# Two convolution projections as one Strassen product, GpSimd's projection sums behind VectorE's merge, and idle products at two waits of TensorE

## The chip, the cores and the metric

One core of a Trainium2 chip runs the whole program. The metric is the device time of one launch in microseconds; the kernel before has 990.34 as the median of three runs (988.91 to 991.51). Its engines are TensorE (PE, and PEld for its weight loads), VectorE (DVE), ScalarE (ACT), GpSimd (POOL) and SyncE (SP), which issues all transfers.

## The reference

Two layers on 256 tokens of width 1024, float32. The part that the change touches:

```python
def short_conv_mixer(h_c, b_g, c_g, conv_w, w_out):
    u = c_g * h_c
    y = lax.conv_general_dilated(u, conv_w[:, None, :], ...)     # causal, 3 taps, each channel by itself
    return (b_g * y) @ w_out

def hybrid_layer(...):
    h = rms_norm(x, attn_norm)
    proj = h @ w_in                       # h_c, b_g, c_g (512 columns each), latents, q, k, v, gates (3 x 1024)
    ...
    merged = gates[:, :, 0] * y_a + gates[:, :, 1] * y_b + gates[:, :, 2] * y_c
    x = x + merged @ w_o
    h2 = rms_norm(x, ffn_norm)
    return x + hierarchical_moe(h2, ...)  # 32 experts, two for each token
```

y_b is a latent attention, y_c a stick-breaking attention. All weights, some 288 MB for both layers, come from HBM once.

## The kernel before, in words

**Order by hand.** The program gives each engine its own list of instructions, the same for both layers. A planner, make_plan (L171), numbers PE's products in order, gives each one of the eight PSUM banks (in turn, or by hand with place), and names the engine that reads it; a product's begin waits until the bank's former content has been read. unit_list (L286) is the order in which SP loads weight pieces of 1 MB (units). slots_of_units (L340) gives each the slot of the 14-slot ring, or in the expert stage one of the spare areas, that comes free first, and SP waits for the PE step that frees it (unit_end, L310). SP's list is strictly in order.

**A layer's stages on PE.** The turned x (turn_x, L1054), the v projection (natural, L1037), latents, q and k (blocks, L1024: for each 128 columns of weights, eight matmuls of 256 columns), the scores z, then hc, bg and cg by blocks (L1311), the turned latents (latT), the cumulative sums (cum). Then for each of three branches (0, 2, 1): the gates as a Strassen product (gate_product, L1111), and the branch's output product (branch_product, L1142). A Strassen product here takes seven products of half-size blocks (HALVES, in the order Y_ORDER = 0, 1, 2, 3, 4, 6, 5) for the eight of the plain way; the sums of weight blocks that it needs are made by GpSimd (POOL), and four sums of activation blocks once a layer. At the end of a layer's mixers merged is turned (mT 0 to 3), multiplied by w_o (projection, L1063, two column halves h of seven products k), interleaved with turned blocks of the new x (tr2) and the router's products (route). Then eight quads of four experts: gather, gate, up and down products, scatter.

**hc, bg, cg before.** PE makes each turned (channels on partitions), ScalarE copies hc and bg out of PSUM (copy_pair, L1740), VectorE multiplies hc by cg straight from PSUM (L2153) and runs the three taps (L2162 to L2171).

**VectorE at the z stage.** It makes -|z| (L2128, L2129), then the Newton step of the latents' norm (newton, L1845: six short dependent operations, lines 1849 to 1854), scales the latents, and after ScalarE's Exp and Ln adds and masks l0, l1, z0, z1 (L2139 to L2147).

**The tail of the mixers.** VectorE's gated_sums (L1958) merges four quarters: two operations each (merge, L1955 and L1956), and each quarter's signal lets PE turn it. VectorE's projection_sums (L2250) then makes the four activation sums of the w_o product (L2256, L2257, L2259, L2261). POOL meanwhile makes, for branch 1, the y sums (L887) and act sums (L893), then eight projection sums (projection_sum, L966, two operations each, instruction line 970), of which each product of w_o but three needs one:

```python
b11, b12, b21, b22 = wo_weights(l, 0)
r11, r12, r21, r22 = wo_weights(l, 1)
wait_unit(pool, "wo", l, 0)
projection_sum(1, b12, b12, b11)
wait_unit(pool, "wo", l, 1)
projection_sum(2, wo_t2[0], b22, b12)
```

**Idle products.** keep_awake (L1015) issues n matmuls of the identity with itself into a free bank and waits for them. It is used at the start (8), around the router (2 and 2) and twice before the transfers of the last quad's up weights (5 each, L1556 and L1561). The last quad's down product comes in three column parts (down_part, L1574; 512, 256 and 256 columns), each waiting for its own transfer.

## Time and profile before

| | |
|---|---|
| median of three runs | 990.34 us (988.91 to 991.51) |
| the profiled execution | 991.51 us |
| its span | 989.7 us |
| mean granted clock of PE | 0.976 |
| busy: PE, PEld | 911.8 us (92%), 553.4 us (56%) |
| busy: DVE, ACT, POOL | 389.8 us (39%), 230.0 us (23%), 290.8 us (29%) |
| moved from HBM | 286.90 MB read, 291 GB/s over the span |

How to read it: the times of rows are microseconds from the start of the span; a float32 matmul or turn stands as two records of PE, and the ends of PE's records are modelled, so what a stretch of PE costs is best read from start to start. The page cuts the span into 40 slices of 24.7 us. A granted clock of 1.00 is 2.4 GHz, 0.50 is 1.2 GHz. Projections (h, k) of w_o are at L1086, turns of merged at L1171, turned blocks at L1096, route blocks at L1106, the down products at L1199.

### The profile page before, as it was taken

The page shows a single profiled execution, that of the slowest core. Times are in us where ns is not written, and L with a number is a line of the kernel's source. Part 1 is how long each engine was busy: PE and PEld are TensorE (multiplying, and loading weights), DVE is VectorE, ACT ScalarE, POOL GpSimd, SP SyncE. Part 2 cuts the span into 40 slices and gives each one's busy share as a digit, 9 for nine tenths or more (in the row PEclk, how much of TensorE's full clock was granted, in tenths as well). Part 3 has the DMA queues.
Part 4 walks back from the last instruction along what each step waited for, and adds up shares of the span by engine and source line. Part 5 has one row for each costly group of instructions (what it writes and reads, how often), then busy time and mean ns, then how long its engine had stood idle before and what let it go on. Part 6 is the DMA issues. An engine that isn't in the chain of part 4 may idle for free.

```text
span 989.7 us, 14120 instructions
## 1 busy us (share of the span) xinstructions
PE 911.8 (92%) x5688; PEld 553.4 (56%) x5688; DVE 389.8 (39%) x720; ACT 230.0 (23%) x532; POOL 290.8 (29%) x256
## 2 busy tenths in 40 slices
PE   8999999999897998997899999999998989996785
PEld 4788645444674554544557885464547645444442
DVE  1415545683754122321140436367656442221013
ACT  3132042523231110111120501325231311111112
POOL 0221086698800000000001403866986000000000
PEclk9999999999999998999999999999999989998998
DMA  8962355467679999999999332545686799999995
GB/s 282 335 246 96 127 170 171 131 254 289 218 298 379 422 424 422 424 422 423 363 289 392 135 138 85 182 159 170 255 309 242 294 405 418 423 422 423 422 416 202
DMA packets 85906, 288.90 MB, mean 292 GB/s; under 512 B 17744, under 2 KB 23888, under 8 KB 63952
## 3 DMA queue, kind: packets, MB, share of 16 engines
q1 hardware_dynamic: 85840, 287.97, 75.9%
q8 instruction: 47, 0.77, 0.3%
q14 instruction: 19, 0.16, 0.0%
HBM read 286.90 MB, written 1.05 MB: 291 GB/s over the span
## 4 chain that ended last, share of the span: by engine, by line
PE 74%; DMA 12%; DVE 7%; issue 2%; SPq 2%; POOL 1%; ACT 1%; DVEq 0%; POOLq 0%; ACTq 0%
PE bank L1033 14%; PE bank L1126 13%; PE bank L1182 7%; DMA ring<-in_w_exp_down 6%; PE bank L1160 6%; DMA area<-in_w_exp_down 6%; PE bank L1049 5%; PE bank L1210 4%; PE bank L1199 4%; PE bank L1525 4%; PE bank L1086 4%; DVE area L2394 1%; SPq L839 1%; DVE ring L1955 1%; POOL ring L887 1%
## 5 line engine op out<-in xcount | busy, mean ns | idle before, releaser
L935 POOL TENSOR_TENSOR ring<-ring 128x512 f32<-128x512 f32 x96 | 129.2, 1378 | 167.7 <-PE bank L1126 101.5
L1033 PE MATMUL bank<-hT,ring 128*128 128x256 f32 x640 | 139.0, 379 | 0.0
L1033 PEld LDWEIGHTS bank<-hT,ring 128*128 128x128 f32 x640 | 121.4, 190 | 17.2 <-issue 0.6
L1182 PE MATMUL bank<-ring,area 128*32 128x256 f32 x1376 | 116.6, 390 | 12.3 <-DMA ring<-in_w_exp_up 12.1
L999 POOL TENSOR_TENSOR rope_t<-area 128x128 f32<-128x128 f32 x32 | 12.1, 399 | 345.3 <-PE bank L1550 297.5
L1126 PE MATMUL bank<-ring 128*128 128x512 f32 x192 | 83.8, 594 | 0.0
L1182 PEld LDWEIGHTS bank<-ring,area 128*32 128x32 f32 x1376 | 57.0, 112 | 41.9 <-issue 18.0
L1182 PE MATMUL bank<-area 128*32 128x256 f32 x512 | 69.6, 387 | 2.7 <-ACT area L1797 2.5
L1210 PE MATMUL bank<-area 128*128 128x512 f32 (+1 forms) x136 | 65.5, 621 | 5.7 <-DVE area L2405 5.7
L1199 PE MATMUL bank<-ring,area 128*32 128x512 f32 (+1 forms) x356 | 56.4, 603 | 15.1 <-DMA area<-in_w_exp_down 7.9
L1525 PEld LDWEIGHTS bank<-area 128*128 128x128 f32 x512 | 61.8, 198 | 10.3 <-issue 10.3
L1160 PE MATMUL bank<-ring,area 128*128 128x512 f32 x144 | 64.7, 594 | 0.9 <-POOL ring L887 0.9
L1525 PE MATMUL bank<-area 128*128 128x128 f32 x512 | 62.6, 282 | 1.8 <-issue 1.8
L1126 PE MATMUL bank<-ring,hT 128*128 128x512 f32 x144 | 63.8, 592 | 0.0
L2393 DVE TENSOR_SCALAR area<-area 128x256 f32<-128x256 f32 x16 | 4.7, 294 | 144.0 <-ACT area L1806 144.0
L1126 PEld LDWEIGHTS bank<-ring 128*128 128x128 f32 x192 | 36.1, 190 | 45.0 <-issue 44.5
L1049 PE MATMUL bank<-ring,area 128*128 128x416 f32 (+1 forms) x128 | 52.4, 567 | 0.0
L1797 ACT ACTIVATE area<-bank,gains 128x128 f32<-128x128 f32 x64 | 18.3, 369 | 138.8 <-PE bank L1525 138.8
L1199 PE MATMUL bank<-area 128*32 128x512 f32 (+1 forms) x156 | 43.4, 628 | 7.6 <-DVE area L2398 4.6
L1210 PEld LDWEIGHTS bank<-area 128*128 128x128 f32 x136 | 24.5, 199 | 45.0 <-issue 44.7
L1160 PEld LDWEIGHTS bank<-ring,area 128*128 128x128 f32 x144 | 26.9, 190 | 35.3 <-issue 34.1
L1126 PEld LDWEIGHTS bank<-ring,hT 128*128 128x128 f32 x144 | 27.0, 190 | 32.5 <-issue 32.5
(330 smaller groups left out, 1310.1 us busy)
## 6 DMA issues: line engine op xcount, KB each, us to landing
ring<-in_w_in SPq DMA_DIRECT2D x47, 1024.0 KB, 7.5
ring<-in_w_exp_up SPq DMA_DIRECT2D x44, 1024.0 KB, 16.2
ring<-in_w_exp_gate SPq DMA_DIRECT2D x38, 1024.0 KB, 18.9
ring<-in_w_exp_down SPq DMA_DIRECT2D x35, 1024.0 KB, 18.9
area<-in_w_exp_gate SPq DMA_DIRECT2D x19, 1024.0 KB, 12.1
area<-in_w_exp_down SPq DMA_DIRECT2D x14, 1024.0 KB, 24.8
ring<-in_w_o SPq DMA_DIRECT2D x8, 1024.0 KB, 5.2
area<-in_w_exp_up SPq DMA_DIRECT2D x7, 1024.0 KB, 18.9
```

The costliest lines, as they stand in the source:

```text
L935: last = nc.gpsimd.tensor_tensor(dst[:, cols], x[:, cols], y[:, cols], ALU.subtract)
L999: nc.gpsimd.tensor_tensor(PW[:, t, :, :], Pq[q % 2][:, t, :, :], comb[:, t, QE * q:QE * q + QE].unsqueeze(2).to_broadcast([P, QE, SLOTS]), ...
L1033: mm = pe.matmul(ps[:, b * T:(b + 1) * T], w[c // HC][:, c % HC, c0:c0 + P], hT[:, c, :], start=c == 0, stop=c == DC - 1)
L1049: mm = pe.matmul(ps[:, 0:w[0].shape[2]], hraw[:, c, t * P:(t + 1) * P], w[c // HC][:, c % HC, :], start=c == 0, stop=c == DC - 1)
L1086: mm = pe.matmul(ps[:, 0:WB], left[:, c, :], right[:, c, :], start=c == 0 and not onto, stop=c == HC - 1, skip_group_check=True)
L1126: mm = pe.matmul(ps[:, :], left[:, c, :], right[:, c, :], start=c == 0, stop=c == HC - 1)
L1160: mm = pe.matmul(ps[:, :], left[:, c, :], right[:, c, :], start=c == 0 and not onto, stop=c == 1, skip_group_check=True)
L1182: mm = pe.matmul(ps[mine, 0:FE], xe[:, c, mine], in_unit(name, l, QE * pr + e)[:, c, :], start=c == 0, stop=c == DC - 1, skip_group_check= ...
L1199: mm = pe.matmul(ps[e * SLOTS:(e + 1) * SLOTS, 0:width], aT[:, c, 1, e * SLOTS:(e + 1) * SLOTS], down_unit("ed", l, QE * pr + e)[:, c, c0: ...
L1210: mm = pe.matmul(bank[4 + j][:, at:at + width], sS[:, t * P:(t + 1) * P], yS[:, c0:c0 + width], start=False, stop=pr == QUADS - 1, skip_gr ...
L1525: mm = pe.matmul(ps[:, cc * P:(cc + 1) * P], xn[:, t, c * P:(c + 1) * P], Pq[pr % 2][:, t, :, :], start=t == 0, stop=t == TT - 1)
L1797: ins = act.activation(xe[:, c, :], B("gather", l, pr, 1)[:, cc * P:(cc + 1) * P], ACT.Copy, scale=gains[l][:, 1, c:c + 1])
```

## The change

- hc and cg become one Strassen product g with tokens on partitions: seven products of four matmuls of 512 columns. GpSimd makes four weight sums for it, into the weights' own slots and into gx; ScalarE copies products 1, 2, 4 and 6 to four rows of work space and VectorE adds 0, 3 and 5, multiplies the halves of cg and hc, and PE turns the result (uT), which ScalarE copies to hc. Products 3 and 5 use product 0's bank, product 4 uses product 2's.
- The order of the units, and with it the slots, changes: gs, gx, hc, cg, cg, hc, bg.
- GpSimd waits for the first product of VectorE (pair_ready) before its gate sums of the first branch.
- Projection sum 1 moves into GpSimd's sums of branch 1, ahead of the wait for y product 0; after sum 2 GpSimd waits for VectorE's last left sum (wo_sums), and the rest are reordered so that each comes in the order in which PE wants it.
- Idle products: 5 after the first tile's turns in layer 0, 8 before the last quad's down part 0 in both layers.

```diff
 def unit_list():
-        for name in ("vs", "lat", "qs", "ks", "hc", "bg", "cg"):
+        for name in ("vs", "lat", "qs", "ks"):
             units += [(name, l, h) for h in range(2)]
-        units += [("gs", l, 0), ("gx", l, 0), ("gb", l, 0), ("gq", l, 0)]
+        units += [("gs", l, 0), ("gx", l, 0)]
+        units += [("hc", l, 0), ("cg", l, 0), ("cg", l, 1), ("hc", l, 1), ("bg", l, 0), ("bg", l, 1)]
+        units += [("gb", l, 0), ("gq", l, 0)]
...
 # GpSimd, branch_sums of branch 1, after the act sums
+                if b == BRANCHES[2]:
+                    p11, p12, p21, p22 = wo_weights(l, 0)
+                    wait_unit(pool, "wo", l, 0)
+                    projection_sum(l, 1, p12, p12, p11)
                 wait_pe(pool, "y", l, b, 0)
...
 # GpSimd, ahead of the gate sums
+                wait_unit(pool, "hc", l, 0)
+                wait_unit(pool, "cg", l, 0)
+                pair_sum(1, b12, b12, b11)
+                wait_unit(pool, "cg", l, 1)
+                pair_sum(2, t2_unit(l), b22, b12)
+                wait_pe(pool, "g", l, 0)
+                pair_sum(3, b11, t2_unit(l), b11)
+                wait_pe(pool, "g", l, 1)
+                pair_sum(4, b21, t2_unit(l), b21)
+                pool.wait_ge(pair_ready, TT * l + 1)
+                wait_pe(pool, "g", l, 3)
...
 # GpSimd, the projection sums
                 wait_unit(pool, "wo", l, 1)
-                projection_sum(2, wo_t2[0], b22, b12)
+                projection_sum(l, 2, wo_t2[0], b22, b12)
+                pool.wait_ge(wo_sums, 3 * (l + 1))
+                wait_pe(pool, "wo", l, 0, 1)
+                projection_sum(l, 3, b21, wo_t2[0], b21)
+                wait_pe(pool, "wo", l, 0, 0)
+                projection_sum(l, 4, b11, wo_t2[0], b11)
                 wait_unit(pool, "wo", l, 2)
-                projection_sum(3, r12, r12, r11)
+                projection_sum(l, 5, r12, r12, r11)
...
 # TensorE
+            def pair_product(l, k):
+                ps = begin("g", l, k)
+                if k == 2:
+                    pe.wait_ge(act_sums, 4 * (l + 1))
...
+                    pe.wait_ge(pair_weight_sums, 4 * l + {2: 1, 3: 2, 5: 3, 6: 4}[k])
...
+                for c in range(HC):
+                    mm = pe.matmul(ps[:, :], left[:, c, :], right[:, c, :], start=c == 0 and not onto, stop=c == HC - 1,
+                                   skip_group_check=True)
...
                             turn_x(l, t, half)
+                        if t == 0:
+                            keep_awake(bank[7], AWAKE_LAST)
...
-                for name in ("hc", "bg", "cg"):
-                    for j in range(2):
-                        blocks(name, l, name, 0, (name, l, j), j)
+                for k in Y_ORDER:
+                    pair_product(l, k)
+                for j in range(2):
+                    blocks("bg", l, "bg", 0, ("bg", l, j), j)
+                for t in range(TT):
+                    pe.wait_ge(pair_ready, TT * l + t + 1)
+                    ps = begin("uT", l, t)
+                    for c in range(CB):
+                        mm = pe.transpose(ps[:, c * P:(c + 1) * P], pair_rows[2 * t][:, c * P:(c + 1) * P], ident[:])
+                    mm.then_inc(pe_done, 1)
...
+                        keep_awake(begin("down", l, pr, 0), AWAKE_FIRST)
                         down_part(0)
...
 # ScalarE
+                pair_copy(1, 0)
                 act.wait_ge(z_abs, l + 1)
                 act.activation(l0[:, :, :], l0[:, :, :], ACT.Exp)
                 link(act.activation(l1[:, :, :], l1[:, :, :], ACT.Exp))
+                pair_copy(2, 2)
...
-                copy_pair("hc", l, hc)
+                pair_copy(4, 1)
+                pair_copy(6, 3, -1.0)
                 copy_pair("bg", l, bg)
+                act.wait_ge(pair_ready, TT * l + TT)
...
 # VectorE
                 newton(3, [(0, 2, QR), (2, 4, KVR)])
+                wait_pe(dve, "g", l, 0)
+                wait_read(dve, "g", l, 1)
+                done(pair_add(0, 0), "g", l, 0)
...
+                wait_pe(dve, "g", l, 3)
+                wait_read(dve, "g", l, 4)
+                done(pair_add(3, 1), "g", l, 3)
+                so_far()
+                dve.tensor_tensor(pair_rows[0], pair_rows[0], pair_rows[1], ALU.mult).then_inc(pair_ready, 1)
                 keep = before[:, :].unsqueeze(1).to_broadcast([P, H, P])
...
+                pair_add(5, 2)
+                done(pair_add(5, 3), "g", l, 5)
+                so_far()
+                dve.tensor_tensor(pair_rows[2], pair_rows[2], pair_rows[3], ALU.mult).then_inc(pair_ready, 1)
```

## Rows read from the trace of the kernel before

**Rows 1.** The page: GB/s of 40 slices, then the chain's shares by engine.
```profile
GB/s 282 335 246 96 127 170 171 131 254 289 218 298 379 422 424 422 424 422 423 363 289 392 135 138 85 182 159 170 255 309 242 294 405 418 423 422 423 422 416 202
...
PE 74%; DMA 12%; DVE 7%; issue 2%; SPq 2%; POOL 1%; ACT 1%; DVEq 0%; POOLq 0%; ACTq 0%
```

**Rows 2.** Windows: busy by engine, then granted clock, DMA share, GB/s.
```profile
12.00:14.00 2.00, 2.00 (x4) 0.91 (x3) 0.02 (x1) 1.90 (x8) 0.00 (x0) 0.54 1.05 402
300.00:305.00 5.00, 5.00 (x82) 2.66 (x78) 0.77 (x2) 1.11 (x3) 0.76 (x2) 1.00 0.96 329
974.00:976.00 2.00, 2.00 (x16) 0.51 (x12) 0.00 (x0) 0.27 (x1) 0.00 (x0) 0.50 0.65 223
```

**Rows 3.** The chain in order of time: start, length, what, records.
```profile
10.56 15.43 PE bank L1049 x32
...
68.85 41.64 PE bank L1033 x192
...
497.76 0.87 PE bank L1060 x8
...
504.09 10.30 PE bank L1049 x24
...
557.24 41.64 PE bank L1033 x192
```

**Rows 4.** Timeline of PE at the start: start, length, [idle before, releaser].
```profile
9.40 1.16 PE L1060 MATMUL bank<-ident,xs 128*128 128x128 f32 x8 [2.12 <-DMA xs<-in_x]
```

**Rows 5.** Timeline of VectorE and GpSimd, 72 to 79 us.
```profile
72.38 1.22 DVE L2129 SCALAR_TENSOR_TENSOR area<-area 128x1024 f32<-128x1024 f32 x1
...
73.11 5.33 POOL L935 TENSOR_TENSOR ring<-ring 128x512 f32<-128x512 f32 x4 [6.51 <-DMA ring<-in_w_in]
...
73.52 1.31 DVE L1849 TENSOR_SCALAR nst<-nst 128x2 f32<-128x2 f32 x2
...
74.87 2.36 DVE L1852 TENSOR_TENSOR nst<-nst 128x4 f32<-128x4 f32 x2
...
78.51 0.16 DVE L1854 TENSOR_TENSOR nst<-nst 128x4 f32<-128x4 f32 x1
```

**Rows 6.** Timeline of VectorE around the merges of branch 1.
```profile
236.15 0.69 DVE L1941 TENSOR_TENSOR ring<-ring 128x512 f32<-128x512 f32 x1
...
251.88 0.68 DVE L1969 TENSOR_TENSOR area<-area,bank 128x512 f32<-128x512 f32 x1
252.59 1.69 DVE L1955 TENSOR_TENSOR ring<-ring,area 128x512 f32<-128x512 f32 x1
```

**Rows 7.** Timeline of PE, 251 to 278 us: turns, a route block, product (1,3).
```profile
251.40 0.63 PE L1171 MATMUL bank<-ident,area 128*128 128x128 f32 x4 [0.17 <-DVE area L1956]
...
256.09 0.63 PE L1171 MATMUL bank<-ident,area 128*128 128x128 f32 x4 [0.61 <-DVE area L1956]
...
259.44 0.63 PE L1171 MATMUL bank<-ident,area 128*128 128x128 f32 x4 [0.99 <-DVE area L1956]
...
266.74 0.60 PE L1106 MATMUL bank<-wr,area 128*128 128x36 f32 x4 [1.12 <-DVE area L2266]
...
275.68 1.89 PE L1086 MATMUL bank<-area 128*128 128x256 f32 x8
```

**Rows 8.** Timeline of GpSimd: the y sums of branch 1, the last projection sums.
```profile
240.61 5.51 POOL L887 TENSOR_TENSOR ring<-area,ring 128x512 f32<-128x512 f32 x4 [3.19 <-PE bank L1160]
...
264.76 5.40 POOL L970 TENSOR_TENSOR ring<-area,ring 128x512 f32<-128x512 f32 x4
```

**Rows 9.** Timeline of PE: the last quads' down parts; five idle products (L1019).
```profile
489.78 0.59 PE L1199 MATMUL bank<-area 128*32 128x512 f32 x1 [1.09 <-DVE area L2398]
...
492.66 0.40 PE L1199 MATMUL bank<-area 128*32 128x256 f32 x1 [0.96 <-DMA ring<-in_w_exp_down]
...
965.73 1.28 PE L1019 MATMUL bank<-ident 128*128 128x128 f32 x10
...
972.49 4.48 PE L1199 MATMUL bank<-ring,area 128*32 128x512 f32 x32 [2.46 <-issue]
```

More of the change, by code:

```diff
@@ L189, in make_plan @@
             p.add(("z", l, j), "act")
-        for name, by in (("hc", "act"), ("bg", "act"), ("cg", "dve"), ("latT", "dve")):
+        for k in Y_ORDER:
+            by = "dve" if k in (0, 3, 5) else "act"
+            if k in (3, 5, 4):
+                p.place(("g", l, k), by, p.jobs[("g", l, {3: 0, 5: 0, 4: 2}[k])][1])
+            else:
+                p.add(("g", l, k), by)
+        for name, by in (("bg", "act"), ("uT", "act"), ("latT", "dve")):
             for j in range(2):
@@ L558, in build @@
         y_used = sem("y_used")
+        pair_weight_sums = sem("pair_weight_sums")
+        pair_ready = sem("pair_ready")
         wo_sums = sem("wo_sums")
@@ L714, in wo_weights @@
             return [half_unit("wo", l, 2 * h + k)[:, :, WB * n:WB * (n + 1)] for k in range(2) for n in range(2)]
+        pair_rows = [area[:, a0:a0 + 512] for a0 in (mark + 2 * CB * T, mark, mark + 2 * CB * T + 512, mark + 512)]
         def work_rows(l):
@@ L876, in _, with projection_sum @@
             assert n[0] == CONSTS_N
+            def projection_sum(l, n, dst, x, y):
+                for c in range(2):
+                    rows = slice(2 * c, 2 * c + 2)
+                    last = nc.gpsimd.tensor_tensor(dst[:, rows, :], x[:, rows, :], y[:, rows, :], ALU.subtract)
+                last.then_inc(wo_weight_sums, 1)
+                pool.wait_ge(wo_weight_sums, 8 * l + n)
             def branch_sums(l, b):
@@ L939, in _, with pair_sum @@
                 wait_slot(pool, "gx", l)
+                def pair_sum(n, dst, x, y):
+                    for c in range(HC):
+                        cols = slice(512 * c, 512 * (c + 1))
+                        last = nc.gpsimd.tensor_tensor(dst[:, cols], x[:, cols], y[:, cols], ALU.subtract)
+                    last.then_inc(pair_weight_sums, 1)
+                    pool.wait_ge(pair_weight_sums, 4 * l + n)
+                b11, b21, b12, b22 = (unit(name, l, h) for name in ("hc", "cg") for h in range(2))
+                wait_unit(pool, "hc", l, 0)
[9 more added lines that the diff above has]
+                wait_pe(pool, "g", l, 3)
                 for b in BRANCHES:
@@ L1109, in route_block @@
                     mm.then_inc(pe_done, 1)
+            def pair_product(l, k):
+                ps = begin("g", l, k)
+                if k == 2:
+                    pe.wait_ge(act_sums, 4 * (l + 1))
+                at = sums(l)
+                left = (hT[:, 0:HC, 0:P], hT[:, HC:DC, 0:P], at[:, 0], at[:, 1], at[:, 3], at[:, 2], hT[:, HC:DC, P:T])[k]
+                if k in (0, 1):
+                    wait_unit(pe, "hc", l, k)
+                elif k == 4:
+                    wait_unit(pe, "cg", l, 1)
+                else:
+                    pe.wait_ge(pair_weight_sums, 4 * l + {2: 1, 3: 2, 5: 3, 6: 4}[k])
+                right = (unit("hc", l, 0), unit("hc", l, 1), unit("cg", l, 0), t2_unit(l), unit("cg", l, 1), unit("hc", l, 0), unit("hc", l, 1))[k]
+                right = right.rearrange("p (c n) -> p c n", c=HC)
+                onto = k in (3, 4, 5)
+                for c in range(HC):
+                    mm = pe.matmul(ps[:, :], left[:, c, :], right[:, c, :], start=c == 0 and not onto, stop=c == HC - 1,
+                                   skip_group_check=True)
+                mm.then_inc(pe_done, 1)
             def gate_product(l, b, k):
@@ L1737, in _ @@
                 link(act.activation(l1[:, :, :], l1[:, :, :], ACT.Exp))
+                pair_copy(2, 2)
                 act.activation(l0[:, :, :], l0[:, :, :], ACT.Ln, bias=1.0)
                 act.activation(l1[:, :, :], l1[:, :, :], ACT.Ln, bias=1.0).then_inc(z_sp, 1)
-                copy_pair("hc", l, hc)
+                pair_copy(4, 1)
+                pair_copy(6, 3, -1.0)
                 copy_pair("bg", l, bg)
+                act.wait_ge(pair_ready, TT * l + TT)
+                for t in range(TT):
+                    wait_pe(act, "uT", l, t)
+                    done(act.activation(hc[:, :, t * P:(t + 1) * P], B("uT", l, t)[:, :], ACT.Copy), "uT", l, t)
                 wait_read(act, "cum", l, 5)
@@ L2129, in _, with pair_add @@
                 dve.scalar_tensor_tensor(out=l1[:, :, :], in0=z1[:, :, :], scalar=-1.0, in1=z1[:, :, :], op0=ALU.mult, op1=ALU.min).then_inc(z_abs, 1)
+                def pair_add(k, row):
+                    return dve.tensor_tensor(pair_rows[row], pair_rows[row], B("g", l, k)[:, :], ALU.add)
                 dve.wait_ge(lat_ss, l + 1)
                 newton(3, [(0, 2, QR), (2, 4, KVR)])
+                wait_pe(dve, "g", l, 0)
+                wait_read(dve, "g", l, 1)
+                done(pair_add(0, 0), "g", l, 0)
                 for t in range(TT):
@@ L2159, in _ @@
                     done(ins, "latT", l, j)
-                wait_read(dve, "cg", l, 1)
+                wait_read(dve, "uT", l, 1)
                 for c in range(CB):
```

43 lines of the change are left out of this document (17 added, 26 removed).

## The prediction

> **What bounds the kernel now.** The page's chain puts TensorE (PE) at 74% and weight transfers (DMA) at 12% of the span, and the line of GB/s has two plateaus near 422, one in each layer's expert stage [rows 1]. The windows show where the first plateau begins: 300 to 305 us still stands at 329 GB/s [rows 2], and the slice of 297 to 322 has 379, the next 422 [rows 1]; from there to the end of the layer the queue is full and PE waits for it. Up to about 302 us every transfer is let go by a step of PE that frees a slot. So a microsecond taken out of PE ahead of the experts moves the whole stream by a microsecond, and with it the layer's end; one taken out of PE amid the experts is worth nothing. Layer 1 repeats layer 0 in the mixers, 388.4 us later (the block of hc, bg and cg at 557.24 for 68.85, 41.64 us in both [rows 3]), so each cost is read in layer 0 and paid twice.
>
> **Prices of PE.** A matmul stands as two records. The chain gives a record of 256 columns 41.64/192 = 0.217 us, one of 512 columns 10.30/24 = 0.429, and a transpose of 128 columns 0.87/8 = 0.109 [rows 3].
>
> **Part 1, idle products after the first tile.** PE waits 2.12 us for the second tile of x; the granted clock is 0.54 (the 1.2 GHz level for nearly all of it) in 12 to 14 us [rows 4, 2]. The 32 records that follow take 15.43 us [rows 3] where 32 x 0.429 = 13.73 is their price at full clock: 1.7 lost; the 8 transposes take 1.16 [rows 4], not 0.87: 0.3 lost. Five idle products are 10 records, 1.28 us [rows 9], so the gap shrinks to about 0.8 us. Idle gaps of 1.09 and 1.12 us elsewhere [rows 9, 7] are followed by matmuls at full pace. I take the clock as held: **-1.9 us**. If it is not: 0. Nothing is worse, as the products end before the tile lands at 9.4.
>
> **Part 2, the two projections as one Strassen product.** Removed from PE: 64 matmuls, 128 records x 0.217 = 27.8 us. Added: 7 products of 4 matmuls, 56 records x 0.429 = 24.0, and 8 transposes, 16 x 0.109 = 1.7. Net -2.0 us a layer, if nothing waits. What could wait:
>
> - *Weights.* hc, cg, cg, hc are loaded in that order; their slots are the 11th to 14th in layer 0, all free from the start, and bg takes those of vs. In layer 1 the last three wait for the last down product, as three of the six did. From wy on, the slots come free at the same products as before, bar six behind other steps of this stage. No cost; the cover is the qs and ks blocks, some 28 us of PE.
> - *GpSimd (POOL).* Four more sums of four operations; four took 5.33 us beside a busy VectorE [rows 5]. Sums 1 and 2 fall under qs and ks. Sum 3 follows product 0 (68.85 + 3.43 = 72.3), sum 4 ends near 83; product 6 is sixth and starts near 90. No wait.
> - *The bank of product 3.* It is product 0's, which VectorE must first have added (pair_add 0), and that add is queued behind newton. Before, newton starts at 73.52 with one POOL sum beside it; of its six short operations the middle ones take 1.2 each (2.36 for two), each standing out one POOL operation, and the last takes 0.16, when the sum has ended [rows 5]. Now sums 3 and 4 run back to back beside it, so the last pays 1.2 also: newton ends at 73.52 + 1.31 + 2.36 + 2 x 1.2 + gaps = 79.8, pair_add 0 (one input in PSUM, 0.68 in [rows 6]) at 80.5. Product 3 would start at 68.85 + 3 x 3.43 = 79.1. **Stall 1.4 us a layer.** Below, 0.3, if the last operation slips between two sums; above, 2.7, if L2129 (72.38, [rows 5]) comes after the sum's first operation and stands that out too.
>
> L2129 and the first sum now come within 0.1 us of each other, where POOL began 0.7 later before [rows 5]. The Trainium skill (SBUF — State Buffer, "Who interferes with whom") says that of a VectorE operation with two SBUF inputs and a GpSimd operation that reads SBUF the one that issues first holds the shared port for its whole length and the other blocks fully; by that rule a GpSimd first start costs one whole operation, 1.3, and the stall is the 2.7 of my upper end rather than 1.4. The trace agrees in kind: an add with one operand in PSUM takes 0.68 in the middle of a POOL sum, merges with two in SBUF take 1.7 [rows 6].
>
> - *The bank of product 5* needs pair_add 3, after ScalarE's Exp and Ln and VectorE's softplus. Product 4 ends near 87.4, its copy at 88.1, the add at 88.8; product 5 is due at 90.8. Hidden, by 2 us.
> - *The transposes uT* need both VectorE products. POOL is held until the first (89.6), then runs 11 us of gate sums beside VectorE's five mask operations (5.6 us alone, some 10 so): pair_ready 2 at about 102, transposes due at 108 after bg. Hidden. ScalarE's copies to hc end at 110.4, before VectorE is through with latT and can begin the taps; their cover is the 24 us of gate products. Gate sums 1 and 2 end at 101, wanted after 117.
>
> So part 2 is -2.0 + 1.4 = -0.6 a layer, **-1.2 us**.
>
> **Part 3, the projection sums.** The merges that release the turns of merged are TensorTensor 128x512 with both inputs in SBUF: 1.69 us at 252.59, the first of six such up to 265 (four merges, L2259, L2261), but 0.69 for the same shape at 236.15, which fell between two POOL operations [rows 6]. Each costs about 1.0 too much; PE waits 0.61 and 0.99 at the turns and 1.12 before the first route block, the last behind the left sums [rows 7]. By starts, not modelled ends: from 251.40 to 266.74 PE has 12.1 us of work in 15.3. The change moves sum 1 into POOL's idle 3.19 us at 237.4 to 240.61 [rows 8], where 2.7 fits; sum 2 then runs 246.2 to 249.0, right behind the two y sums and POOL is silent from there to the last left sum. Redone: merges end at 254.0 and 255.4; the two products ahead of turn 2 end at 255.2, so PE sets the pace: turn 3 at 257.3, left sums at 258.5, 260.0 and 260.7, product (0,2) at 259.5, route block at 263.3 in place of 266.74: -3.4.
>
> What is late next: six sums start only at 260.7. Two took 5.40 [rows 8], so 2.7 to 2.9 each: they end at 263.5, 266.3, 269.1, 271.9, 274.8, 277.6. Wanted, 3.4 earlier than before: 266.1 (0,6), 268.1 (0,5), 270.2 (1,2), 272.3 (1,3; 275.68 before [rows 7]), 276.7 (1,6), 278.7 (1,5). All hold, (1,3) by 0.4. At 3.1 each (1,3) would be 0.9 late. I take a remainder of 0.3: **-3.1 a layer, -6.2 us**. Ends: -3.4, and -1.6 with the sums at 3.3.
>
> **Part 4, idle products before the last quad's down part 0.** 16 records and their wait are 2.0 us. In layer 0 down part 0 began at 489.78, 1.09 after the wait for VectorE, without waiting for a transfer; part 1 waited for one until 492.66 [rows 9]. Now part 0 runs 491.7 to 493.4: part 1 is 0.7 late. In layer 1 PE waits 2.46 us anyway, then runs at a clock of 0.50 [rows 2], 4.48 us for parts 0 and 1 [rows 9]; at full clock part 1 ends some 0.8 sooner, its transfer capping the rest, less 0.1 for the products' overhang. **Sum 0.0**, between -0.7 and +0.9.
>
> **Sum.** -1.9 - 1.2 - 6.2 + 0.0 = -9.3 us. The profiled execution took 991.51 (span 989.7), 1.2 above the median of the three runs, 990.34; the difference applies to either, so 982.2 against the first and **981.0 us** against the median.
>
> **Rivals.** *A: the held sums become the bound* (0.15). POOL's six sums cost 3.3 each beside VectorE; part 3 is then -1.6 a layer: 984.0. For: (1,3) has 0.4 of slack. Against: in the tail VectorE mostly reads PSUM, and the last POOL pairs took 2.7. *B: the clock at the start is not held* (0.12), the idle products not doing what they are for: 982.9. The gap is shorter, but x may land later. *C: the bank wait eats everything, slower* (0.05). Place: product 3 behind pair_add 0. If L2129, all six newton operations and pair_add 0 take 1.7 (the contended pace [rows 6]), the add ends at 72.4 + 13.6 = 86.0: a stall of 6.9, after which the clock falls as at 10 us, 1.7 more. Twice 8.6, less parts 1 to 3 without stall (1.9 + 4.0 + 6.2 = 12.1), gives +5.1: 995.4. It decides from a stall with its clock of 6.1 a layer. Against: before, the six took 5.2 in all, 73.52 to 78.67 [rows 5], and an add from PSUM isn't slowed. *D: a stall of 2.7 with a clock drop* (0.10): 2.7 + 1.7 a layer for 1.4, +6.0: 987.0.
>
> **Chances.** Forecast 0.58, A 0.15, B 0.12, D 0.10, C 0.05. The range 977.5 to 987.0 takes in the forecast's bounds (stalls 0.3: -2.2; full part 3: -0.6; part 4: -0.7) and A, B, D. About 3 us (0.3%) is what a measurement can tell from no change. Below 987.4 lie the forecast, A, B and most of D: faster 0.87; same 0.08; slower 0.05.
>
> **What would show it.** The last four merge operations at 0.7 us, POOL being silent, and no idle at the turns; the first route block 3 us nearer the last y product; product 3 with an idle of 1 to 2 us released by VectorE; clock 1.0 in 10 to 14 us; layer 0's part 1 a little late; the plateaus earlier by 5.6 and 8.6 us. I am wrong if the plateau does not move with PE, if product 3 waits over 3 us, or if POOL releases the tail's products.

## The result and the profile after

| | before | after |
|---|---|---|
| median of the runs | 990.25 us (4 runs) | 977.72 us (4 runs, 977.10 to 978.06) |
| profiled execution | 991.51, span 989.7 | 978.06, span 976.3 |

The ratio is 0.9869 (95%: 0.9855 to 0.9884), 13.0 us faster. The profiled executions differ by 13.4; 9.3 was forecast. The sign and the places were right, the sizes were not: 977.7 lies at the low edge of the range (977.5), and the ratio times 990.34 gives 977.4, just below it. Below, "the pair" is the one Strassen product of hc and cg, "the hold" is GpSimd's wait for VectorE's last left sum (wo_sums), and "the tail" is the stretch from the first turn of merged to the first route block.

The lines of after that answer to those of before follow. The window of 12 to 14 us, beside [rows 2]:

```profile
12.00:14.00 2.00, 2.00 (x6) 0.95 (x5) 0.82 (x4) 1.90 (x8) 0.00 (x0) 1.00 1.05 403
```

PE's timeline at the start, beside [rows 4]:

```profile
7.16 1.28 PE L1057 MATMUL bank<-ident 128*128 128x128 f32 x10
8.53 1.13 PE L1098 MATMUL bank<-ident,xs 128*128 128x128 f32 x8
```

The v projection in the chain, beside [rows 3]:

```profile
9.66 13.73 PE bank L1087 x32
```

The granted clock is 1.00 where it was 0.54, and the projection takes 13.73 us for 15.43, as priced. But the tile's transposes begin at 8.53 and not at 9.40, and no transfer ends a wait ahead of them: the second tile of x landed earlier in this execution.

The timeline of VectorE in the newton stretch, beside [rows 5]:

```profile
70.92 1.30 DVE L1930 TENSOR_SCALAR nst<-nst 128x2 f32<-128x2 f32 x2
72.25 2.35 DVE L1933 TENSOR_TENSOR nst<-nst 128x4 f32<-128x4 f32 x2
74.64 1.20 DVE L1934 TENSOR_SCALAR nst<-nst 128x4 f32<-128x4 f32 x1
75.87 0.16 DVE L1935 TENSOR_TENSOR nst<-nst 128x4 f32<-128x4 f32 x1
76.07 0.69 DVE L2214 TENSOR_TENSOR area<-area,bank 128x512 f32<-128x512 f32 x1
```

Product 3 in the chain:

```profile
76.81 3.27 PE bank L1166 x7
```

Product 3 was due at 66.18 + 3 x 3.45 = 76.53, and starts at 76.81: a stall of 0.28. The last newton operation took 0.16 us: it ran from 75.87 to 76.03, between two of GpSimd's sums, where GpSimd has a gap of 0.08 us before its next operation starts at 75.89. It did so in layer 1 as well (559.22, 0.16). The eight new transposes, on PE's timeline:

```profile
104.46 1.04 PE L1380 MATMUL bank<-ident,area 128*128 128x128 f32 x8
105.33 0.82 PE L1388 MATMUL bank<-ident,area 128*128 128x128 f32 x6
```

Eight turns are eight records and 0.87 us from start to start, not sixteen.

The tail of layer 0. VectorE's timeline, two of its last merges, beside [rows 6]:

```profile
247.61 0.69 DVE L2036 TENSOR_TENSOR ring<-ring,area 128x512 f32<-128x512 f32 x1
248.34 0.69 DVE L2037 TENSOR_TENSOR area<-area,ring 128x512 f32<-128x512 f32 x1
```

GpSimd's timeline, beside [rows 8] (L896 are projection sums, L909 y sums):

```profile
232.53 2.50 POOL L896 TENSOR_TENSOR ring<-ring 128x512 f32<-128x512 f32 x2
235.63 5.52 POOL L909 TENSOR_TENSOR ring<-area,ring 128x512 f32<-128x512 f32 x4 [0.61 <-PE bank L1219]
241.22 2.83 POOL L896 TENSOR_TENSOR area<-ring 128x512 f32<-128x512 f32 x2
255.63 5.07 POOL L896 TENSOR_TENSOR ring<-area,ring 128x512 f32<-128x512 f32 x4 [11.58 <-DVE area L2354]
```

PE's timeline, beside [rows 7]:

```profile
246.09 0.60 PE L1230 MATMUL bank<-ident,area 128*128 128x128 f32 x4
...
249.98 0.60 PE L1230 MATMUL bank<-ident,area 128*128 128x128 f32 x4
...
252.15 0.60 PE L1230 MATMUL bank<-ident,area 128*128 128x128 f32 x4
...
257.99 0.53 PE L1144 MATMUL bank<-wr,area 128*128 128x36 f32 x4
```

GpSimd is silent for 11.58 us, the four merge operations of the last two quarters take 0.69 each, PE has no idle at the turns or the route block, and the sums behind the hold take 2.5 us each, so none is late. PE's timeline of layer 1 has a stop that before did not have, and then, beside [rows 9], the idle products at the end:

```profile
713.52 3.60 PE L1185 MATMUL bank<-ring,hT 128*128 128x512 f32 x8
718.02 2.38 PE L1219 MATMUL bank<-ring,area 128*128 128x512 f32 x5 [0.90 <-issue]
...
959.01 2.05 PE L1057 MATMUL bank<-ident 128*128 128x128 f32 x16 [0.52 <-DVE area L2491]
961.12 2.79 PE L1258 MATMUL bank<-ring,area 128*32 128x512 f32 x32
```

**Where the 13.4 us are.** PE's starts at five landmarks, from one to the next, tell it without the idle that records show: the first matmul of a layer's v projection, the first turn of merged (the L1230 block ahead of the one at 246.09), the first route block, and the last block of the program. All kernels of this study stand here, in us:

```
                  v proj.  to turn  to route  to layer 1  to turn  to route  to last
                  starts   layer 0  (tail)    v proj.     layer 1  (tail)    block
before             10.40   238.51   17.83     232.80      237.77   17.83     224.68
after               9.49   234.44   14.06     233.91      236.52   14.06     224.28
pair_alone         12.11   235.41   17.83     233.69      236.53   17.83     223.86
sums_alone         10.29   237.31   14.06     233.37      237.78   14.06     226.61
no_hold             9.85   234.44   14.06     233.79      236.51   14.05     224.25
no_start_idle      11.28   235.75   14.05     234.26      236.52   14.05     223.49
no_end_idle        11.01   234.44   14.06     232.65      236.53   14.05     223.55
end_idle_last_...  10.83   234.43   14.06     233.65      236.53   14.05     223.96
old_order_held     10.75   234.43   14.06     237.16      236.52   14.06     227.97
old_order_free     10.12   234.44   14.82     232.79      236.54   14.83     223.85
hold_without_move   9.73   234.43   14.42     233.54      236.52   14.41     223.96
new_order_alone     9.75   234.44   14.42     233.26      236.52   14.40     223.61
turns_doubled       9.41   235.32   14.05     235.91      237.41   14.05     223.98
bank_moved          9.91   234.43   14.05     232.85      239.41   14.05     223.98
bank_moved_no_...   9.84   234.43   14.06     235.02      239.51   14.06     223.87
gate_bank_5         9.41   234.44   14.05     233.51      235.38   14.06     223.85
```

Before to after: 0.91 by the start of the projection, 4.07 to the first turn (1.7 of clock, 2.4 of the pair), 3.77 in the tail; 1.11 given back in the expert stage; then 1.25 of the pair in layer 1, 3.77 in its tail and 0.40 to the last block: 13.06. The stretches in the mixers repeat to 0.02 us between kernels that do the same work there; those that wait for weights do not. The stretch to the first turn of layer 0 is an exception, as it holds part of the slow clock at the start. Counted from the first transpose of the second tile, the changed kernel takes 235.40 to that turn, no_start_idle 237.11, pair_alone 237.09 and before 239.51: 1.7 for the clock, twice, and 2.4 for the pair. sums_alone takes 239.08, 0.4 less than before: it has no idle products either, but its granted clock was 1.00 again in 12 to 14 us, where before has 0.54.

### The profile page after: what moved, and what is told of

Read it like the earlier page. It is cut to its first block, busy times and chain, and to the rows that moved or that the text cites. A ratio compares the mean times of both kernels' runs of the same rounds, so it can differ in the third digit from the quotient of the medians.

```text
span 976.3 us, 14027 instructions
## 1 busy us (share of the span) xinstructions
PE 903.9 (93%) x5602; PEld 528.0 (54%) x5602; DVE 398.2 (41%) x728; ACT 234.2 (24%) x540; POOL 334.6 (34%) x288
## 4 chain that ended last, share of the span: by engine, by line
PE 75%; DMA 11%; DVE 9%; ACT 2%; issue 2%; POOL 1%; DVEq 0%; POOLq 0%; ACTq 0%
PE bank L1185 13%; PE bank L1071 8%; PE bank L1241 7%; PE bank L1219 6%; DMA area<-in_w_exp_down 6%; DMA ring<-in_w_exp_down 5%; PE bank L1087 5%; PE bank L1124 5%; PE bank L1258 5%; PE bank L1269 4%; PE bank L1593 4%; PE bank L1166 3%; DVE area L2487 2%; PE bank L1057 2%; POOL ring L909 1%
## 5 line engine op out<-in xcount | busy, mean ns | idle before, releaser
L961 POOL TENSOR_TENSOR ring<-ring 128x512 f32<-128x512 f32 x96 | 137.7, 1464 | 58.5 <-PE bank L1185 46.7
L1037 POOL TENSOR_TENSOR rope_t<-area 128x128 f32<-128x128 f32 x32 | 12.1, 399 | 326.4 <-PE bank L1618 298.1
L1241 PE MATMUL bank<-ring,area 128*32 128x256 f32 x1376 | 112.9, 381 | 9.7 <-DMA ring<-in_w_exp_up 8.3
L1071 PE MATMUL bank<-hT,ring 128*128 128x256 f32 x384 | 83.5, 379 | 0.0
L1071 PEld LDWEIGHTS bank<-hT,ring 128*128 128x128 f32 x384 | 73.0, 190 | 11.3 <-issue 1.6
L1258 PE MATMUL bank<-ring,area 128*32 128x512 f32 (+1 forms) x356 | 62.0, 635 | 17.4 <-DMA area<-in_w_exp_down 9.4
L1241 PE MATMUL bank<-area 128*32 128x256 f32 x512 | 67.2, 381 | 2.6 <-ACT area L1878 2.5
L1269 PE MATMUL bank<-area 128*128 128x512 f32 (+1 forms) x136 | 61.4, 588 | 5.7 <-DVE area L2498 5.7
L1593 PEld LDWEIGHTS bank<-area 128*128 128x128 f32 x512 | 59.6, 192 | 9.7 <-issue 9.7
L1593 PE MATMUL bank<-area 128*128 128x128 f32 x512 | 60.5, 276 | 1.8 <-issue 1.8
L971 POOL TENSOR_TENSOR ring<-ring 128x512 f32<-128x512 f32 x32 | 41.5, 1325 | 52.8 <-PE bank L1166 42.4
L1258 PE MATMUL bank<-area 128*32 128x512 f32 (+1 forms) x156 | 50.8, 717 | 8.7 <-DMA ring<-in_w_exp_down 5.1
L1269 PEld LDWEIGHTS bank<-area 128*128 128x128 f32 x136 | 23.1, 189 | 43.6 <-issue 42.5
```

Of the source, the lines that this page charges most:

```text
L961: last = nc.gpsimd.tensor_tensor(dst[:, cols], x[:, cols], y[:, cols], ALU.subtract)
L971: last = nc.gpsimd.tensor_tensor(dst[:, cols], x[:, cols], y[:, cols], ALU.subtract)
L1071: mm = pe.matmul(ps[:, b * T:(b + 1) * T], w[c // HC][:, c % HC, c0:c0 + P], hT[:, c, :], start=c == 0, stop=c == DC - 1)
L1241: mm = pe.matmul(ps[mine, 0:FE], xe[:, c, mine], in_unit(name, l, QE * pr + e)[:, c, :], start=c == 0, stop=c == DC - 1, skip_group_check= ...
L1258: mm = pe.matmul(ps[e * SLOTS:(e + 1) * SLOTS, 0:width], aT[:, c, 1, e * SLOTS:(e + 1) * SLOTS], down_unit("ed", l, QE * pr + e)[:, c, c0: ...
L1269: mm = pe.matmul(bank[4 + j][:, at:at + width], sS[:, t * P:(t + 1) * P], yS[:, c0:c0 + width], start=False, stop=pr == QUADS - 1, skip_gr ...
```

## The experiments

Ratios are to the kernel before on the same chip, with 95% intervals. Few of them tell two changed kernels apart; the table above does.

**1. pair_alone.** Kernel before with the one product only.

```diff
-                for name in ("hc", "bg", "cg"):
+                for k in Y_ORDER:
+                    pair_product(l, k)
...
+                        mm = pe.transpose(ps[:, c * P:(c + 1) * P], pair_rows[2 * t][:, c * P:(c + 1) * P], ident[:])
```

> The kernel before with the one Strassen product of hc and cg in place of the two convolution projections, and nothing else of the change. By the prediction's sum (2.0 less on TensorE, 1.4 of stall at product 3) a layer gains 0.6, so the run is 1.2 us faster than before. By the trace of the changed kernel (the eight turns of the product stand as one record each, 0.87 us instead of 1.74, and product 3 stands only 0.3 us) a layer gains 2.4, so the run is 4.8 us faster. By the rival of the wait for a bank a layer loses, and the run is slower.

0.9950 (0.9934 to 0.9966): 984.26 for 989.64, -5.4 by the medians, with an interval of 3.4 to 6.5. The trace-based figure was 4.8; the starts give 2.4 in layer 0 and 1.24 in layer 1. Layer 1 shows the pair without the clock's part: 237.77 to 236.53, only 1.24 less. Up to the gate products it has the full 2.4, then the stop of 0.90 us under "issue" appears here too (725.17), so it belongs to the pair.

**2. sums_alone.** Kernel before with GpSimd's part only.

```diff
+                if b == BRANCHES[2]:
+                    projection_sum(l, 1, p12, p12, p11)
...
+                pool.wait_ge(wo_sums, 3 * (l + 1))
```

> The kernel before with GpSimd's projection sums held and put in the new order, sum 1 ahead of the last branch's y sums, and nothing else of the change. By the prediction's sum 3.1 us a layer, 6.2 in all. By the trace of the changed kernel 3.8 in layer 0 and 2.7 in layer 1, 6.5 in all. If instead part of what the tail of layer 0 showed was due to another part of the change (the earlier arrival of everything), it gives under 6.

0.9928 (0.9904 to 0.9951): 982.05 for 989.64. Both tails fall from 17.83 to 14.06, 3.77 in each layer. The 2.7 that I had read for layer 1 was 3.77 less the pair's 1.1.

**3. no_hold.** The wait taken out of the changed kernel.

```diff
-                pool.wait_ge(wo_sums, 3 * (l + 1))
```

> The changed kernel without GpSimd's wait for VectorE's three output sums; the new order of its projection sums stays. Theory (GpSimd's operations stretch VectorE's four merges from 0.7 to 1.6 us, and the wait keeps them apart): the two late merges of each layer take over 1.2 us again and the run is 2 to 6 us slower than the changed kernel. Rival (the gain came from moving sum 1 and from the order of the sums, not from keeping apart): within 1 us of the changed kernel.

0.9894 (0.9872 to 0.9917), 978.24. The theory falls: the tail stays at 14.06. GpSimd's timeline:

```profile
250.65 5.61 POOL L896 TENSOR_TENSOR ring<-area,ring 128x512 f32<-128x512 f32 x4 [6.24 <-PE bank L1123]
```

And VectorE's, merges first, then the last output sum:

```profile
249.31 0.68 DVE L2035 TENSOR_TENSOR ring<-ring,area 128x512 f32<-128x512 f32 x1
250.03 0.69 DVE L2036 TENSOR_TENSOR area<-area,ring 128x512 f32<-128x512 f32 x1
...
255.17 1.64 DVE L2353 TENSOR_TENSOR area<-hT,area 128x512 f32<-128x512 f32 x1
```

Sum 3 of the new order waits for a projection product of PE, and that alone kept GpSimd silent until 250.65, when the merges were done at 0.69. Only one output sum still takes 1.64, and PE has slack there.

**4. no_start_idle.** The changed kernel without the first idle products.

```diff
-                        if t == 0:
-                            keep_awake(bank[7], AWAKE_LAST)
```

> The changed kernel without the idle products after the first tile. By the prediction's sum 1.9 us slower, with the granted clock below full speed at 10 to 14 us and a v projection of over 15 us in place of 13.7. If the 0.7 us more that the changed kernel's start showed (its second tile landed earlier) belongs to the idle products too, 2.6 us slower; if it was only how the transfer fell in that execution, 1.9.

0.9891 (0.9871 to 0.9911), 978.26; the profiled spans differ by 2.7, the medians by 0.5 and the ratios by 2.2, with intervals that overlap. So the size rests on the traces. PE's timeline:

```profile
9.92 1.56 PE L1098 MATMUL bank<-ident,xs 128*128 128x128 f32 x8 [2.61 <-DMA xs<-in_x]
```

And the window of 12 to 14 us:

```profile
12.00:14.00 2.00, 2.00 (x4) 0.82 (x3) 0.00 (x0) 1.97 (x7) 0.00 (x0) 0.52 1.05 403
```

Without them the clock falls to 0.52 and the stretch to the first turn is 1.31 longer, the eight transposes ahead of it 0.4: 1.7. In 12 to 14 us all twelve profiles with these idle products have a granted clock of 1.00, the four without them 0.50, 0.52, 0.54 and 1.00 (sums_alone, 0.69 in 10 to 12 us). The rest is the landing of x: the second tile's transposes begin at 8.44 to 10.05 us in the twelve profiles with these idle products (mean 9.04) and at 8.52 to 10.43 in the four without (mean 9.57). The ranges overlap, so that the 0.7 beyond the forecast is mostly how the transfer fell in one execution; whether a part of it belongs to the idle products, four profiles can't tell.

**5. no_end_idle, and 6. end_idle_last_layer.**

```diff
-                        keep_awake(begin("down", l, pr, 0), AWAKE_FIRST)
+                        if l == DEPTH - 1:
+                            keep_awake(begin("down", l, pr, 0), AWAKE_FIRST)
```

(The first has the call in neither layer, the second as shown.)

> The changed kernel without the idle products ahead of part 0 of the last down product, in both layers. Theory (they cost layer 0 about 1.2 to 1.7 us because the down product waits behind them there, and bring layer 1 about 0.8): the run is 0.4 to 0.9 us faster than the changed kernel (977.7), its down product in layer 1 takes over 4 us again in place of 2.8. By the prediction's sum (0.7 and -0.7) no difference. Rival (they bring 1.7 in layer 1 and cost nothing in layer 0, and the later landing of the expert weights explains layer 0): slower by up to 1.7.

> The changed kernel with the idle products ahead of the last down product in the last layer only. Theory: 1.2 to 1.7 us faster than the changed kernel. By the prediction's sum 0.7 faster. Rival (layer 0's loss is the landing of the expert weights and not the idle products): no difference.

977.55 and 978.22, ratios 0.9861 (0.9840 to 0.9883) and 0.9868 (0.9848 to 0.9889). Neither differs from the changed kernel's 0.9869, and the theory of a loss in layer 0 is not borne out. PE at the end, without the idle products:

```profile
957.31 0.51 PE L1250 MATMUL bank<-ident,area 128*128 128x128 f32 x2 [0.50 <-DMA ring<-in_w_exp_down]
959.53 1.92 PE L1258 MATMUL bank<-ring,area 128*32 128x512 f32 x16 [1.72 <-issue]
962.37 1.07 PE L1258 MATMUL bank<-ring,area 128*32 128x256 f32 x16 [0.92 <-DMA ring<-in_w_exp_down]
```

Down part 0 runs at full pace here (1.92 for 16) after an idle of 1.72, and part 1 waits for its weights anyway. From layer 1's first route block to the last block, kernels with the idle products take 223.5 to 224.3 (old_order_held, which has another stop, apart). Those without them take 223.55 (no_end_idle), 223.87 (bank_moved_no_end_idle, below), 223.86 (pair_alone), 224.68 (before) and 226.61 (sums_alone). In the time of a run they are worth nothing that these runs can tell.

What the traces do show is the clock. In four of the five without them (all but no_end_idle) the idle time ahead of part 0 was 2.38 to 2.46 us and the parts behind it ran slowly: 4.29 and 4.48 us for the 32 records of parts 0 and 1 in pair_alone and before, 2.79 in the changed kernel. PE in bank_moved_no_end_idle:

```profile
963.20 2.58 PE L1260 MATMUL bank<-ring,area 128*32 128x512 f32 x16 [2.40 <-issue]
966.08 1.86 PE L1260 MATMUL bank<-ring,area 128*32 128x256 f32 x16 [0.31 <-DMA ring<-in_w_exp_down]
```

From the landing of the last down weights to the start of the last block these four take 1.6 to 2.1 us (mean 1.9), the other twelve kernels 1.0 to 1.7 (mean 1.3). By this the idle products bring about 0.6 us when the wait is that long, an estimate from sixteen traces, while the landing of those weights itself spreads by more. In layer 0 they cost little: from the last turns ahead of part 0 to the layer's last down block before takes 8.45 us and the changed kernel 8.76.

**7 to 10. What keeps the sums off the merges.** The part has three edits: sum 1 earlier, the wait, the new order. no_hold kept the first and third; old_order_free keeps only the first, old_order_held the first two, hold_without_move the last two, new_order_alone only the third. The two with the order of before:

```diff
                 pool.wait_ge(wo_sums, 3 * (l + 1))
-                wait_pe(pool, "wo", l, 0, 1)
-                projection_sum(l, 3, b21, wo_t2[0], b21)
...
+                projection_sum(l, 3, r12, r12, r11)
```

(old_order_free leaves out the first line too.) hold_without_move and new_order_alone have sum 1 where it was:

```diff
-                if b == BRANCHES[2]:
-                    projection_sum(l, 1, p12, p12, p11)
...
+                projection_sum(l, 1, b12, b12, b11)
                 projection_sum(l, 2, wo_t2[0], b22, b12)
```

(new_order_alone has no wait.)

> The changed kernel with GpSimd's projection sums 3 to 8 in the order of before, behind the wait for VectorE's output sums; sum 1 stays where the change put it. If the silence of GpSimd during the merges gives the gain of the tail (3.8 us from the first turn to the first route block), it stays, unless product operand r12 now comes too late; then a wait for GpSimd of up to 3 us appears at that product. If the new order gives it, the tail is back near 17.8 us.

> The changed kernel with sums 3 to 8 in the order of before and without the wait; only the earlier place of sum 1 is left of the part on GpSimd. Theory (sum r12, which waits for nothing, is what runs into the merges): four merges beside GpSimd take 1.6 us again, the tail from the first turn to the first route block is 16 to 17.8 us in place of 14.1, and the run is 4 to 7.5 us slower than the changed kernel. Rival (the earlier place of sum 1 gives the gain): under 2 us slower.

> The changed kernel with sum 1 back behind the last branch's y sums; the wait and the new order of sums 3 to 8 stay. By the runs so far the earlier place of sum 1 carries most of the tail's gain (moved alone: 3.0 of 3.8 us a layer): then sums 1 and 2 lie beside the merges again until about 6 us after the first turn, two of the three stops of the turns come back, and the stretch from the first turn to the first route block is 15.5 to 17 us in place of 14.1: 3 to 6 us slower than the changed kernel. If the wait carries the gain by itself, 14.1 to 15 and under 2 us slower.

> The changed kernel with sum 1 back behind the y sums and without the wait for VectorE; of the part on GpSimd only the new order of sums 3 to 8 is left. In it sum 3 waits for a projection product of TensorE that comes only after two of the three stops of the turns. Theory (each of the three edits by itself keeps GpSimd off the merges that TensorE waits for): from the first turn to the first route block 14.4 to 14.9 us in place of 14.1, within 2 us of the changed kernel. Rival (at least the wait or the earlier place of sum 1 is needed): over 16 us, and 4 us or more slower.

In this order the ratios are 0.9950 (0.9933 to 0.9968), 0.9878 (0.9856 to 0.9899), 0.9877 (0.9858 to 0.9895) and 0.9886 (0.9869 to 0.9902). I had expected the second and third to lose 3 us and more; they lose 0.8 and 0.4 a layer in the tail. The fourth came as its theory has it (14.42 in 14.4 to 14.9), and the first kept the tail at 14.06 but stopped behind it. Sum 1 moved by itself gives 3.01 of 3.77, the new order by itself 3.41, and the wait adds nothing to either that has the new order. GpSimd's timeline in old_order_free:

```profile
244.74 3.28 POOL L896 TENSOR_TENSOR ring<-ring 128x512 f32<-128x512 f32 x2
249.57 6.08 POOL L896 TENSOR_TENSOR ring<-area,ring 128x512 f32<-128x512 f32 x4 [1.54 <-PE bank L1123]
```

With one sum fewer to do behind the y sums, r12 ends at 248.0 and the next must wait for PE until 249.57. Of the four merge operations of the last two quarters three (at 248.24, 248.96 and 249.57) take 0.69 and only the last, at 250.29, takes 1.64 again. Before, three sums stood there, from 246.20, and GpSimd was busy until 270 without a gap. With the old order the wait does harm: 986.23 us, 8.5 above the changed kernel. PE's timeline in old_order_held:

```profile
264.66 3.41 PE L1124 MATMUL bank<-ring,hT 128*128 128x256 f32 x8 [2.55 <-POOL ring L896]
```

In that order b21, the operand of product (0,6), is the third sum behind the wait and ends at 264.5; the product waits 2.55 us for GpSimd, then runs mostly at the 1.2 GHz level (granted clock 0.50 in 264.7 to 266.7), 3.41 us for 1.89. So the new order is what makes the wait harmless, and the wait itself is not needed. The wait alone was not tried.

**11. turns_doubled.** Each uT turn done twice.

```diff
-                    for c in range(CB):
+                    for c in [*range(CB), *range(CB)]:
```

> The changed kernel with each of the eight 128x128 turns of the product done twice a layer (the second writes the same again). If a turn costs what one record says (0.109 us), 0.87 us a layer and 1.7 in all; by the prediction, which counted two records a turn, 1.7 a layer and 3.5 in all.

0.9890 (0.9868 to 0.9913). To the first turn of merged: +0.88 in layer 0, +0.89 in layer 1. PE's timeline:

```profile
104.38 1.91 PE L1380 MATMUL bank<-ident,area 128*128 128x128 f32 x16
106.12 0.82 PE L1388 MATMUL bank<-ident,area 128*128 128x128 f32 x6
```

One record a turn, 0.109 us.

**12 to 14. The stop in layer 1.** The planner's list of banks gave a cause for the "issue". The stage of hc, bg, cg and latT took eight turns of the rotation and now takes ten, so the last gate product of the last branch lies two banks on: in bank 2 in layer 0, but in bank 3 in layer 1, and bank 3 is fixed for the branch's first output product. VectorE's timeline in the changed kernel shows the read of that gate product:

```profile
717.23 0.69 DVE L2024 TENSOR_TENSOR ring<-ring,bank 128x512 f32<-128x512 f32 x1 [2.01 <-PE bank L1185]
```

It ends at 717.92, and PE starts at 718.02.

```diff
+        if l == 1:
+            p.at += 1
         for k in range(AHEAD):
             p.add(("p", l, 1, k), "dve")
```

```diff
-            p.add(("p", l, 1, k), "dve")
+            if l == 1 and k == PRODUCTS - 1:
+                p.place(("p", l, 1, k), "dve", 5)
+            else:
+                p.add(("p", l, 1, k), "dve")
```

(The first is bank_moved, and with the end's idle products out, as in no_end_idle, bank_moved_no_end_idle; the second is gate_bank_5.)

> The changed kernel with the rotation of the PSUM banks advanced by one ahead of the last branch's gate products of layer 1, so that the last gate product and the first output product of that branch lie in different banks. The planner's list shows them in one bank in every kernel that has the one product, and in layer 1 alone. Theory: the stop of 0.90 us put down to issue at that place in layer 1 is the read of the bank by VectorE (it ends 0.1 us before TensorE starts); it goes, the stretch from the layer's v projection to its first turn falls from 236.5 to 235.4 us, and the run is 1.1 us faster. Rival (the stop is the loading of instructions): it stays, and no difference.

> The bank moved as in the run above and the idle products at the end taken out of both layers. Theory (those idle products give nothing that can be measured): the time of the kernel with the bank moved alone, within 0.7 us, so about 1.1 us below the changed kernel. Rival (they are worth something in the last layer): over 1 us slower than the bank moved alone.

> The changed kernel with only the last gate product of layer 1's last branch put in PSUM bank 5, which nothing reads or writes then; all other banks stay. Theory (bank 3 was still being read by VectorE when the first output product of the branch wanted it, and advancing the whole rotation made a new wait of 2.4 us elsewhere): the 0.90 us stop goes and no other comes, the stretch from layer 1's v projection to its first turn falls from 236.5 to 235.4 us, and the profiled run is about 1 us below the changed kernel's. Rival (a stop always comes back at the next bank): no difference or slower.

bank_moved, 0.9892 (0.9874 to 0.9910): the stop is gone, so it was the bank, but another came earlier, and the stretch is 2.9 longer. The second run, 0.9888 (0.9869 to 0.9908), repeats it. PE's timeline in bank_moved:

```profile
695.07 5.30 PE L1187 MATMUL bank<-ring,hT 128*128 128x512 f32 x8 [2.41 <-DVE area L381]
```

gate_bank_5, 976.14 us (975.13 to 976.85), 0.9861 (0.9843 to 0.9878), has neither stop. Its PE:

```profile
713.03 3.60 PE L1188 MATMUL bank<-ring,hT 128*128 128x512 f32 x8
716.47 5.31 PE L1222 MATMUL bank<-ring,area 128*128 128x512 f32 x12
```

235.38 us in place of 236.52: 1.14 less, as expected to 0.02. Its interval overlaps the changed kernel's, so that the gain over it rests on the stretch, which in the eleven others with the pair and this bank lies between 236.51 and 236.54, or 0.89 above where turns are doubled. It is the version to keep: clearly faster than the kernel before, and by this stretch 1.1 us faster than the changed one.

## Why the prediction was right and wrong

- **What bounds the kernel**: PE ahead of the experts, transfers behind. Right: in the chain, the first transfer of layer 0's experts that PE waits for landed 9.3 us earlier (464.28 to 454.98), and 7.6 of the 8.75 us won by the first route block reached layer 1. The missing 1.1 us is not explained. From the first route block to layer 1 fifteen kernels take 232.65 to 235.91 us (the sixteenth, with a stop of its own, 237.16), and no edit sorts them, so that the 1.1 lies within their spread of 3.3. No run took the transfers by themselves; it stays open. One figure of that paragraph is wrong, without consequence: from 68.85 to 557.24 it is 488.4 us and not 388.4.
- **Part 1 (-1.9)**: right in mechanism, 1.7 by no_start_idle. The 0.3 that the sum takes for the eight transposes was not there to win: their 1.16 was a length with a modelled end, and the same eight take 1.13 at full clock in the changed kernel. By starts (9.40 to 10.40, and 8.53 to 9.49) they differ by 0.04. What is left is the 1.7 of the v projection. The other 0.9 by which it starts earlier (10.40 to 9.49) is when x landed.
- **Part 2 (-0.6 a layer)**: the step that failed most. Two terms were mis-sized: the transposes (16 x 0.109 = 1.7 a layer; measured 0.87) and the stall of product 3 (1.4; measured 0.28, my lower end). The first was a contradiction in my own text: a transpose had been read at 0.109 a record, eight records for the eight of a tile [rows 3], and I doubled them by the rule for matmuls; the note ahead of the rows that a turn stands as two records is wrong in the same way. From the start of the stage to latT it is 41.54 us before (68.78 to 110.32) and 39.15 after (66.18 to 105.33): the pair gives 2.4 a layer. And one term was missing: I checked the banks of products 3 and 5 inside the pair, and not what its extra banks do to the rotation behind it. That cost 1.1 in layer 1, and only there: "paid twice" did not hold for banks.
- **The stall**: newton's last operation took 0.16 and not 1.2. VectorE's L2210 began at 69.78, ahead of GpSimd's first sum at 70.03, and took 1.22, what L2129 took [rows 5]: my upper end, 2.7, needed the other order. The Trainium skill (SBUF — State Buffer, "Who interferes with whom") says that the operation that issues first is not the one held up; by that the first sum should not have slowed L2210. The trace agrees: L2210 took 1.22 in both kernels, and it was GpSimd's first operation that took 2.10 in place of some 1.27.
- **Part 3 (-3.1 a layer)**: the contention was right, the size low, 3.77. By my own working PE has 12.1 us of work in 15.3 from 251.40 to 266.74; after, the same stretch takes 11.90 (246.09 to 257.99), 3.44 less, my upper end. The turn at its head gives 0.33 more, which I had left out. The idle shown before a record understates a stop: the turn at 259.44 shows 0.99 [rows 7] and came 3.35 behind the one before, where it now comes 2.17 behind: 1.18. And the 0.3 held back for late sums was not needed: they take 2.5 each. What I had wrong besides is which edit gives it: a gap on GpSimd at the merges, which the earlier sum 1 or the new order makes without the hold.
- **Part 4 (0.0)**: right in the sum, and the mechanism of both halves was seen. Layer 0 loses 0.3 where 0.7 was forecast; in layer 1 the clock is held, but of the 0.8 only an estimated 0.6 can be read, and none in the time of the run.
- **Rivals**: A (sums late) did not come; B no; C and D no, at product 3. A wait for a bank did come, but at a place that no rival named, and it cost 1.1 us.

Sum of the parts by experiments: 1.7 + 2.4 + 1.25 + 2 x 3.77 = 12.9, against 13.0 by the ratio. Of the 3.6 us that the forecast of 9.3 lacks to 12.9, part 2 has 2.4 and part 3 has 1.3, and part 1 gives back 0.2. That the sum meets the ratio so closely is in part luck: it leaves out the earlier landing of x (0.9) and the last stretch (0.4), which happen to make up for the 1.1 given back in layer 0's expert stage.

## What to carry to other kernels

When a chain of work on one engine disturbs another, ask what lets each step of it go: here one step that has to wait for a product (by its place in the order, or by an earlier start) made nearly the same gap as an explicit wait, and was not paid for with late operands. When an edit takes a different number of PSUM banks, list the bank, the reader and the last user of every product behind it, in each layer; a stop under "issue" whose end is 0.1 us behind a read on VectorE can be a bank, as it was here. Measure stops from start to start over stretches that PE paces, and count records of each form from a row of that form.

## What the runs showed that was not expected

- Stretches paced by PE repeat to 0.02 us from one kernel's profile to another's, while those that wait for weights spread by 3.3 us, and the start of the transposes that wait for the second tile of x by 2 us (8.44 to 10.43). An edit worth 1 us is seen in the first and lost in a median.
- The length of an idle time alone does not tell whether the granted clock falls. It fell to the 1.2 GHz level after 2.12 to 3.04 us at the start without the idle products, after 2.46 us at the end of the kernel before, and after 2.55 us in old_order_held. It was 1.00 after 1.72 us in no_end_idle, and also after 2.30 us at the start of old_order_held, where ten records of idle products ran just ahead of the gap. At the start of the kernel before it was still 1.00 for the first 1.0 us of work behind the gap (9.40 to 10.40) and fell then.
